# A Mamba-2 mixer's eight sample states: the state as the moving operand, in four column quarters

**Trace summary.** How to read it: one execution, slowest core, us unless ns; L and a number is a source line. 1 busy time by engine, 2 the same in 40 slices (tenths; PEclk the granted TensorE clock), 3 DMA queues, 4 the chain that set the end, 5 groups by cost and what they waited for, 6 DMA issues and landing times.

```text
span 1773.2 us, 22727 instructions
## 1 busy us (share of the span) xinstructions
PE 1699.4 (96%) x8350; PEld 1441.8 (81%) x8350; DVE 1029.2 (58%) x1916; ACT 389.5 (22%) x956; POOL 128.7 (7%) x205
## 2 busy tenths in 40 slices
PE   8999988999999999999999999999999999999994
PEld 6777667778888888877888888888888888888883
DVE  6556855465534554466788776677433554444454
ACT  2322021123100220013324432344001320023100
POOL 1001300000000000001101110111000000000001
PEclk9999989999999999999999999799999999999997
DMA  8213621165466655523333343244032432353211
GB/s 305 66 60 104 195 88 38 39 212 191 189 236 233 255 202 190 214 68 125 146 134 108 134 145 134 66 152 179 38 131 95 155 131 107 131 190 148 90 48 48
DMA packets 50640, 244.63 MB, mean 138 GB/s; under 512 B 7832, under 2 KB 11096, under 8 KB 45424
## 3 DMA queue, kind: packets, MB, share of 16 engines
q1 hardware_dynamic: 37776, 124.07, 20.5%
q0 software_dynamic: 12624, 119.21, 17.5%
q10 hardware_dynamic: 144, 0.09, 0.0%
HBM read 227.89 MB, written 82.53 MB: 175 GB/s over the span
## 4 chain that ended last, share of the span: by engine, by line
PE 87%; DVE 8%; issue 2%; DMA 1%; ACT 1%; DVEq 0%; SPq 0%; ACTq 0%
PE bank L971 43%; PE bank L567 31%; PE bank L1145 3%; PE bank L1042 1%; PE bank L1060 1%; PE bank L1065 1%; DMA ring<-units 1%; PE bank L1074 1%; DVE yrstd L2084 1%; PE bank L678 1%; DVE conv L2046 1%; DVE gt L1551 0%; DVE ss L2128 0%; PE bank L633 0%; PE bank L690 0%
## 5 line engine op out<-in xcount | busy, mean ns | idle before, releaser
L567 PE MATMUL bank<-hn,ring 128*128 128x260 f32 x2240 | 539.0, 394 | 8.4 <-ACT xs L1398 4.5
L567 PEld LDWEIGHTS bank<-hn,ring 128*128 128x128 f32 x2240 | 420.9, 194 | 74.7 <-issue 11.8
L971 PE MATMUL bank<-hid,ring 128*128 128x260 f32 x1024 | 231.0, 382 | 0.0
L971 PEld LDWEIGHTS bank<-hid,ring 128*128 128x128 f32 x1024 | 194.6, 190 | 29.9
L971 PE MATMUL bank<-hid,ssum 128*128 128x260 f32 x768 | 174.2, 382 | 0.0
L971 PEld LDWEIGHTS bank<-hid,ssum 128*128 128x128 f32 x768 | 145.9, 190 | 22.4
L971 PE MATMUL bank<-hn,ring 128*128 128x260 f32 x512 | 123.3, 383 | 1.8 <-DVE hnt L1837 1.8
L971 PE MATMUL bank<-hnt,ring 128*128 128x260 f32 x512 | 123.0, 382 | 0.0
L971 PE MATMUL bank<-hnt,ssum 128*128 128x260 f32 x512 | 118.0, 383 | 1.6 <-DVE hid L1866 1.6
L1857 DVE TENSOR_TENSOR u<-bank,p1c 128x260 f32<-128x260 f32 x48 | 20.6, 428 | 161.2 <-PE bank L971 159.1
L971 PEld LDWEIGHTS bank<-hn,ring 128*128 128x128 f32 x512 | 97.2, 190 | 17.1 <-DVE hnt L1837 2.3
(11 more groups left out here) (369 smaller groups left out, 2074.7 us busy)
## 6 DMA issues: line engine op xcount, KB each, us to landing
ring<-units SPq DMA_DIRECT2D x224, 512.0 KB, 4.3
seg<-cums POOLq DMA_DIRECT2D x8, 1024.0 KB, 4.8
ss<-ssm POOLq DMA_DIRECT2D x8, 1024.0 KB, 7.8
xb<-sxs POOLq DMA_DIRECT2D x8, 1024.0 KB, 5.1
out_ssm<-ss POOLq DMA_DIRECT2D x8, 1024.0 KB, 5.9
out_win_k<-cache_k POOLq DMA_DIRECT2D x8, 1022.0 KB, 9.0
out_win_v<-cache_v POOLq DMA_DIRECT2D x8, 1022.0 KB, 6.7
gath<-cache_k POOLq DMA_DIRECT2D x12, 256.0 KB, 6.3
```

The source lines that it names most:

```text
L567: x = mm(half(n), ring[:, s, k], src[:, first + k, cols], start=start and k == blocks[0], stop=last and k == blocks[-1])
L971: x = mm(bank[:, 0:LO], weight(m, w, q % (DC // 2)), operand(m, q), start=q == 0 and m not in (2, 3), stop=q == every - 1, skip_group_chec ...
```

**Old kernel.**

- time, median of 3 runs: 1778.42 us (1776.77 to 1781.15)
- span of the profiled execution: 1773.2 us
- mean granted TensorE clock: 0.979 of full speed
- TensorE products, busy: 1699.4 us, 96% of the span
- TensorE weight loads, busy: 1441.8 us, 81%
- VectorE, busy: 1029.2 us, 58%
- ScalarE, busy: 389.5 us, 22%
- GpSimd, busy: 128.7 us, 7%

**Reference program.**

```python
# 8 samples, 8 groups of B and C, 4 heads per group, head width 64, state width 128
def ssd_chunked(x, dt, a_neg, bm, cm, s0):
    '''h_t = exp(dt_t A) h_{t-1} + dt_t x_t B_t^T ; y_t = h_t C_t'''
    ...
    return y, s_fin.reshape(bsz, n_h, hp, n_s)

y, ssm_new = ssd_chunked(xs, dt, -jnp.exp(a_log.astype(f32)), bm, cm, ssm_state)
y = y + d_skip.astype(f32)[:, None] * xs.astype(f32)
```

**Patch.** The state becomes the moving operand, 256 columns at once. The stationary operand is a block of 32 columns per sample, `own_c`, that is zero except for one column, which holds the sample's C: sample b's C stands in column b of its block, written by one strided VectorE copy in each group. The eight samples' products go to four quarters of 32 output rows, samples b and b+4 accumulated in quarter b % 4. ScalarE copies the 128x256 result to `srows`, and two products with a 128x8 selection matrix `pick` bring it back to features by samples. The states' products now stand before `project(3)`, which is no longer interleaved, and the two turning products behind it. Both tiles lie in `std`, which the mixer doesn't otherwise use. Three semaphores that earlier stages have used are carried on.

```diff
--- before.py
+++ after.py
@@ -185,6 +185,7 @@
         nega = sb("nega", [P, CH_ALL])
         parm = sb("parm", [P, CG, PW])
         deltac = sb("deltac", [NB, NB])
+        pick = sb("pick", [P, NB])
         fold = sb("fold", [P, CH_ALL])
 
 
@@ -318,6 +319,9 @@
         cumrows = late_yout[0:CH_ALL, 9 * many + NB * CH_ALL:9 * many + NB * CH_ALL + TP]
         xb = sb("xb", [P, NB, CJ * CHD], stack=c)
         c.close()
+        own_c = std[:, 0:NB * (P // 4)].rearrange("p (b c) -> p b c", b=NB)
+        own_diagonal = std[:, 0:NB * (P // 4 + 1):P // 4 + 1]
+        srows = std[:, NB * (P // 4):NB * (P // 4) + GW]
         cums = nc.dram_tensor("cums", (CH_ALL, TP), F32, kind="Internal").ap()
         sxs = nc.dram_tensor("sxs", (CG, NB * GW), F32, kind="Internal").ap()
 
@@ -353,6 +357,17 @@
         BASE0 = [U_UP0 // RING] * RING
         BASE1 = [U_SSD // RING + (CG if s < SSD_UNITS else 0) + (U_UP1 - U_OUT1) // RING for s in range(RING)]
 
+        CARRIED = dict(own_c_ready=("sample_q_spread", NB), sample_rows_out=("gate_logits", GP),
+                       sample_turned=("pv_done", HP))
+
+        def carried(name):
+
+            return sem(CARRIED[name][0])
+
+        def reached(name, n):
+
+            return sem(CARRIED[name][0]), n + CARRIED[name][1]
+
         def turns_before(n):
 
             return n // 2
@@ -365,7 +380,7 @@
         const_tiles = dict(ident=ident, tri=tri, normc=normc, rotm=rotm, cos=cos, sin=sin,
                            lncount=lncount, selb=selb, rep=rep, ownhead=ownhead, delta=delta, tri64=tri64,
                            mask64=mask64, wglow=wglow, wgate=wgate, bgate=bgate, wonorm=wonorm, wdt=wdt,
-                           dtb=dtb, nega=nega, parm=parm, deltac=deltac, foldb=foldb, fold=fold)
+                           dtb=dtb, nega=nega, parm=parm, deltac=deltac, pick=pick, foldb=foldb, fold=fold)
         block = ctx.enter_context(nc.Block())
 
         @block.sync
@@ -1030,20 +1045,24 @@
                            conv[:, d, 3, t * P:(t + 1) * P], start=True, stop=True)
                 x.then_inc(sem("cb_ready"), 1)
 
-            def sample_y(g, d, products):
-
+            def sample_states(g):
 
                 pe.wait_ge(sem("cbm_ready"), g + 1)
+                pe.wait_ge(*reached("own_c_ready", g + 1))
                 pe.wait_ge(sem("ssm_stepped"), g * 2 + 2)
-
-                def some(m):
-                    for n in range(m * 2 * NB // (products - 1), (m + 1) * 2 * NB // (products - 1)):
-                        i, b = n // NB, n % NB
-                        x = mm(B[6][:, n:n + 1], flat(ss0[:, b, 2 * i:2 * i + 2, :]),
-                               conv[:, d, 3, TP + b:TP + b + 1], start=True, stop=True, skip_group_check=True)
-                        if n == 2 * NB - 1:
-                            x.then_inc(sem("ssm_read"), 1)
-                return some
+                for b in range(NB):
+                    q = b % 4
+                    x = mm(B[6][P // 4 * q:P // 4 * q + P // 4, 0:GW], own_c[:, b], flat(ss0[:, b]), start=b < 4,
+                           stop=b >= 4, skip_group_check=True)
+                x.then_inc(sem("ssm_read"), 1)
+
+            def sample_turn(g):
+
+                pe.wait_ge(*reached("sample_rows_out", g + 1))
+                for i in range(2):
+                    x = mm(B[6][:, i * NB:(i + 1) * NB], srows[:, i * P:(i + 1) * P], pick[:], start=True,
+                           stop=True, skip_group_check=True)
+                x.then_inc(carried("sample_turned"), 1)
 
             def ssd_intra(g):
 
@@ -1081,7 +1100,7 @@
                     x = mm(B[4 + j][:, 0:cols.stop - cols.start], ones, ysq[:, 0, cols], start=True, stop=True)
                 x.then_inc(sem("ysq_summed"), 1)
 
-            def ssd_mix(g, d, project, products=2 * DC):
+            def ssd_mix(g, d, project):
 
                 if not isinstance(g, int) or g > 0:
                     pe.wait_ge(sem("y_read"), g)
@@ -1090,7 +1109,9 @@
                 ssd_cb(g, d)
                 project(1)
                 project(2)
-                project(3, sample_y(g, d, products))
+                sample_states(g)
+                project(3)
+                sample_turn(g)
                 ssd_intra(g)
                 project(4)
                 ssd_inter(g, d)
@@ -1157,7 +1178,7 @@
                 for j, part in (((0, 0),), ((1, 0),), ((0, 1),), ((1, 1),), ((2, 0),), ((2, 1), (3, 0)))[step]:
                     out_ahead(j, part, between)
 
-            ssd_mix(CG - 1, 1, last_project, 2 * (DC - 2))
+            ssd_mix(CG - 1, 1, last_project)
             out_ahead(3, 1)
             pe.wait_ge(sem("yout_ready"), CG)
             for j in range(AHEAD):
@@ -1461,6 +1482,9 @@
                 decays(3)
                 if nxt is not None:
                     conv_in(nxt, 2)
+                act.wait_ge(sem("ssm_read"), g + 1)
+                run(srows, B[6][:, 0:GW], ACT.Copy).then_inc(carried("sample_rows_out"), 1)
+                if nxt is not None:
                     conv_tanh(nxt, 1 - d, 2)
                     conv_in(nxt, 3)
                     conv_tanh(nxt, 1 - d, 3)
@@ -2116,7 +2140,7 @@
                 for i in range(2):
                     mdo(V.tensor_tensor(xdt[:, 2 * i:2 * i + 2], pair(4 + i),
                                         steps[:, 2 * i:2 * i + 2].unsqueeze(3).to_broadcast((P, 2, CJ, CHD)),
-                                        ALU.mult), "xdt_ready" if i else None)
+                                        ALU.mult))
                 if prev is not None:
                     normed(prev, 1 - d)
                 def step_states(half):
@@ -2138,6 +2162,7 @@
                 dve.wait_ge(sem("cb_ready"), g + 1)
                 mdo(V.tensor_tensor(cbm[:], B[6][:].rearrange("p (t q) -> p t q", t=NT),
                                     tri[:].unsqueeze(1).to_broadcast((P, NT, P)), ALU.mult), "cbm_ready")
+                mdo(V.tensor_copy(own_diagonal, conv[:, d, 3, TP:T]), CARRIED["own_c_ready"][0])
                 step_states(0)
                 step_states(1)
                 if nxt is not None:
@@ -2149,7 +2174,7 @@
                 for i, j in enumerate((2, 3, 0, 1)):
                     dve.wait_ge(sem("seg_expd"), g * 4 + (i + 1))
                     mdo(V.tensor_tensor(seg[:, j], seg[:, j], cbm[:], ALU.mult), "seg_ready")
-                dve.wait_ge(sem("ssm_read"), g + 1)
+                dve.wait_ge(*reached("sample_turned", g + 1))
                 mdo(V.tensor_tensor(yT[:, :, TP:T], yT[:, :, TP:T],
                                     B[6][:, 0:2 * NB].rearrange("p (i b) -> p i b", i=2), ALU.add), "sample_y_read")
                 if nxt is not None:
@@ -2217,6 +2242,7 @@
             do(V.tensor_copy(by_group(F_CUM, NT), sums(0)))
             do(V.tensor_tensor(by_group(F_END, NT), sums(1), by_group(F_CUM, NT), ALU.subtract), "dt_folded")
             dve.wait_ge(sem("tab_ready"), 1)
+            do(V.memset(std[:, 0:NB * (P // 4)], 0.0))
             mix(0, 0, 1, None)
             with dve.Fori(0, (CG - 2) // 2) as i:
                 mix(i * 2 + 1, 1, i * 2 + 2, i * 2)
@@ -2273,6 +2299,7 @@
     out["foldb"] = k[:, None] % (P // 4) // AH == np.arange(NB // 2)[None, :]
     out["ownhead"] = k[:, None] % AH == np.arange(AW)[None, :] // AD
     out["delta"] = out["deltac"] = np.eye(NB)
+    out["pick"] = k[:, None] == (b % 4 * (P // 4) + b)[None, :]
     out["fold"] = np.tile(np.eye(CH_ALL), (P // CH_ALL, 1))
     same = (k[:, None] // CH == k[None, :] // CH) & (k[:, None] <= k[None, :])
     out["tri64"] = same
```

**Forecast.** The prediction took TensorE, busy 96% of the span, as the bound. Removing 3.59 us per group and adding about 1.0 and 0.5 to 0.8 saves 14 to 17 us over eight groups: 1763 us, range 1756 to 1772.

**Outcome.** Faster: a run takes 1.3% less time than it did.

| | before | after |
|---|---|---|
| time, median | 1779.79 us (4 runs, 1776.77 to 1785.46) | 1755.00 us (4 runs, 1753.43 to 1757.63) |
| ratio, 95% interval | | 0.9866 (0.9834 to 0.9897) |
| span of the profiled execution | 1773.2 us | 1751.8 us |
| mean granted TensorE clock, profiled execution | 0.979 | 0.986 |
| TensorE products, busy | 1699.4 us | 1671.9 us |

The change makes the kernel 24.8 us faster by the medians, 21.4 us in the two profiled executions. The forecast was 1763, with a range of 1756 to 1772: the direction was right, the gain was larger than forecast. The kernel before varies more from run to run than the one after: in 33 further runs it took 1764.4 to 1785.9 us with a median of 1777.51, by which the gain is 22.5 us.

What follows compares the result with a forecast made beforehand.

Steps and rivals of the forecast that it cites:

- The products' own time: TensorE, each group's samples' output: 3.59 us removed, about 1.0 and 0.5 to 0.8 added, so 14 to 17 us saved overall.
- The way to a slower kernel: States products not overlapping, 3 us more, and ScalarE's copy late, about 1.5 us, per group: about 1792 us; slower 0.03.
- just fit: Around unit 3's end: copy can follow 958.29, needed near 964.5; mask products end at 964.4, about when their readers begin.
- some tenths: Possible loss per group at ScalarE's copy and VectorE's mask products, more after a loop turn, where VectorE is late.
- The step that failed: Summing over the mixer's groups: 1.8 to 2.1 us fall away per group, eight times, 14 to 17 us, all on the path.
- the first theory: Behind loop turns: after a wait lowers TensorE's clock, narrow products keep it low; issued as a block, low stretches under 5 us.

**Why the forecast was right in its direction and too small in its size.**

The change gained 24.8 us by the medians (ratio 0.9866, 0.9834 to 0.9897). By the 33 further runs of the kernel before it is 22.5. Its main cause is the shorter work of TensorE on the samples' output, 16.3 us. The rest, 6 to 8.5 us, is what was left of 10 to 12 us gained through TensorE's clock, chiefly behind the two turns of the mixer's loop, after some 6 us had been given back in waits. The forecast had the first term and neither of the other two. These two work against each other, and so it was partly luck that the measured 1755.0 lies only 1 us below the forecast's range of 1756 to 1772.

- **The products' own time: right.** The forecast took 3.59 us per group for the sixteen single-column products between the wide ones of one weight unit, 1.0 us for eight 256-column products in four overlapping quarters and 0.5 to 0.8 for two turning products, so 14 to 17 us in eight groups. The undisturbed groups went from 55.44 to 53.41 us, the states' products took 1.00 us, and the two turning products made the path 0.54 longer. With the loop written out in both kernels, so that nothing waits, the change was worth 1757.74 - 1741.42 = 16.3 us. With all eight products in one quarter they took 3.64 us and the kernel 1770.28 us: the overlap alone carries about 15 us of the gain.
- **The way to a slower kernel: its sum is off.** The forecast priced products without overlap and a late copy by ScalarE at 1792 us. Its own terms, 4.5 us more in each of eight groups on top of 1763, give 1799. Neither came about.
- **ScalarE's copy and VectorE's mask products "just fit": half right.** In an undisturbed group the copy ended 5.2 us before it was needed, and TensorE waited for neither. In the groups behind a loop turn VectorE is late: in group 5 its first operation came after 3.94 us of idle time before the change and 5.90 after it, put down to nothing that the profile shows, against 0.21 in an undisturbed group. The forecast allowed "some tenths", "more in the groups after a loop turn", but put no term for it into its sum. TensorE's waits on VectorE in the mixer went from 3.9 to 10.1 us, so 6.2 us were given back.
- **The step that failed: the sum counted each product at the full clock in all eight groups and left out the clock behind the loop turns.** Before the change, behind the two turns of the loop, the granted clock fell to 1.2 GHz after a wait of about 2 us and stayed there for 6.8 and 20.7 us; after it, behind waits of 2.56 and 1.58 us, for 3.4 and 3.5 us. The 20.6 us less are worth 10.3 us, and group 5 alone shrank by 7.38, where an undisturbed group shrank by 2.03. The terms nearly close in the profiled pair: 16.3 + 10.3 - 6.2 = 20.4 against 21.4 measured.
- **That this is the change's doing and no accident of two executions:** span times (1 - mean clock), the time that the lower level takes, has a median of 41 us in 33 runs of the kernel before and of 29 in four of the kernel after. A mean clock of 0.983 or more was seen in only 4 of those 33 runs, but in all 18 runs of the kernels with the loop and at most one such product per group: 4 of the kernel after, 4 with fifteen of the sixteen left out, 10 with all eight products in one quarter. At an equal clock of 0.983 the kernel before took 1768.4 to 1768.8 us and the one after 1753.4 and 1757.6, about 13 us less; the rest of the gain goes with the clock. The kernel before isn't always in the long stretch (its runs go from 1764.4 us at a mean clock of 0.985 to 1785.9 at the low end of its clocks, 0.972), so some runs of it lose little. With sixteen single-column products that nobody reads put back into the changed kernel, the long stretch came back (24 us) and the time went to 1787.07 us, though 2 of its 10 runs had a clock of 0.984 and 0.985. With fifteen of the sixteen left out of the kernel before, it was gone, and group 5 shrank by 9.45 us. With the loop written out TensorE didn't wait for VectorE's states, and there was no low stretch either, although the products were all there. So the long stretch takes both, a wait that brings the clock down and narrow products behind it. They make it possible and not certain: without them the six stretches behind turns in three traces were all of 3.4 or 3.5 us; with them the six in three traces were 6.8, 20.7, 6.8, 10.3, 3.4 and 24.
- **Where the first theory fell:** it blamed the place of the narrow products, between wide ones. Issued as one block they cost the same 3.63 us, left 6.8 and 10.3 us at 1.2 GHz behind the turns, and brought the clock down for 3.4 us even in groups without a wait on VectorE before it, which the interleaved ones never did; the time stayed at 1778.29 us. So the place between wide products is not what holds the lower level.
- **Open:** which property of them holds the lower level, the single moving column or the two 128-column weight loads for so little work. No run separated the two. Open too is why the level returned in the middle of the narrow products behind one turn and only after the last of them behind the next.

Seen by the loop turns the account is the same: writing the loop out saves 20.1 us in the kernel before (1777.79 to 1757.74) and 13.6 in the one after (1755.00 to 1741.42). The 6.5 us between them are what the change gained beyond its products.

The Trainium skill's "TensorE: Matmul & The Clock Gate", section "Part 1: The HAM clock gate", says that "the default state is throttled, and activity releases the throttle". The traces agree in that the clock fell behind TensorE's waits and came back while it worked, after 3.4 or 3.5 us where no single-column products stood. They also show what this sentence doesn't tell: with narrow products between the wide ones the lower level lasted 20.7 us, though TensorE's busy share was full (22.50 of 22.50 us) in that stretch.

**What to carry to other kernels.**

In this kernel a float32 product of a single column costs TensorE about 0.22 us, the price of its two weight loads, whether it stands between wide products or in a block; make the large operand the moving one, and put products of 32 stationary columns into four quarters of the output rows, where sixteen records took 1.0 us instead of 3.6. When you price such a change, look at the granted clock of every group and not only at the cleanest one: sixteen narrow products put back cost 3.6 us in an undisturbed group, 10.8 in the group where the clock then stayed low (60.30 to 71.05 us), and 2.1 behind the other turn. A single pair of executions doesn't tell the size of such a term: here only the mean clock of many runs did. And ask which engine is late behind a loop turn, because a faster TensorE there turns part of its gain into waits.

**What the runs showed of the hardware beyond that.**

- A busy TensorE at the lower clock: over 22.5 us the products' records left no gap, and the granted clock was 0.54. With the loop written out and so without waits on VectorE's states, the same products left it at 1.00 for 422.5 us.
- Waits of 1.6 to 2.7 us can bring the clock down: behind both loop turns, in all six traces of kernels with the loop, it fell after such a wait. Not each of them did it: behind the second turn of the changed kernel a wait of 2.60 us (to 1119.86) left the clock at 1.00, and it fell behind the next one, of 1.58 us (to 1130.07).
- A loop turn is dear on VectorE: in group 5 of the kernel before its first operation started after 3.94 us idle and the third after 1.31 us more, both put down to "issue". The kernel before with the mixer's loop of three passes written out on three engines took 1757.74 us, 20 us less. In the traces 17.7 us of that lie in the two groups behind the turns: 3.9 of waits and 13.8 of the lower clock. The mean clock of the runs went from about 0.977 to 0.986.
- Sixteen weight loads of 128 columns twice over, with nothing but single columns to multiply, took 3.63 us as a block, 0.11 us each, though the record of each shows 190 ns.
